# Start of a two-block transformer layer: first loads in smaller pieces and another order, with filling products on TensorE

## What was changed

The first memory tile is loaded in two halves, the mk weights in pieces of k 0, 1, 2-3, 4-5 and 6-7, and the loads are interleaved; x is loaded after the mv weights instead of before them. TensorE begins with eight products of zeros and ones, whose result is not used; VectorE sets these operands in place of GpSimd. The mk product has its own function, in which the steps of the two tiles are interleaved and each group of transposes stands just before the steps that need it. The gains (all but the memory's) and the positions are issued by ScalarE after it has squared the memory rows, and are transposed after mk; VectorE takes them after it has normalized x. Waits of the engines on GpSimd's constants are dropped or moved to where the constants are first used.

```diff
@@ semaphores
-        first_landed = [sem(f"first_landed{i}") for i in range(2)]
+        first_landed = [sem(f"first_landed{i}") for i in range(4)]
+        fill_ready = sem("fill_ready")
-        mem_landed = [sem(f"mem_landed{t}") for t in range(TT)]
+        mem_landed = [sem(f"mem_landed{i}") for i in range(3)]
@@ TensorE, project()
-                if name != "mk":
-                    wait_chunk(name)
+                wait_chunk(name)
...
-                        if name == "mk":
-                            if i % 4 == 0:
-                                wait_drained(pe, ("mem", t, i // 4))
-                            if t == 0 and i in (0, 2):
-                                pe.wait_ge(first_landed[i // 2], 16)
-                            elif (t, i) == (0, 4):
-                                wait_chunk(name)
@@ TensorE, begin
+            def fill(n):
+                for _ in range(n):
+                    nc.tensor.matmul(ACC[0][:, 0:512], zeros_h[:, :], ones_h[:, :].unsqueeze(1).broadcast_to([P, 4, P]),
+                                     start=True, stop=True)
+
+            pe.wait_ge(fill_ready, 1)
+            fill(6)
             pe.wait_ge(ident_ready, 1)
             pe.wait_ge(mem_gain_landed, 16)
             nc.tensor.transpose(ACC[1][:, 0:8], GR[0:8, :], ident[0:8, 0:8]).then_inc(mem_gain_turned, 1)
-
-            def turn_mem(t):
-                pe.wait_ge(mem_landed[t], 16)
-                for g in range(2):
-                    turn(2 * t + g, ("mem", t, g))
-
-            def turn_rest(done, total):
-                if done == 4:
-                    turn_mem(1)
-                    pe.wait_ge(gains_landed, 16 * (len(gains) - 1))
-                    nc.tensor.transpose(ACC[1][:, 512:512 + GC_N], GR[:, :], ident[0:GC_N, 0:GC_N]).then_inc(gains_turned, 1)
-
-            turn_mem(0)
-            pe.wait_ge(consts_ready, 1)
-            project("mk", R2T, after=turn_rest)
-            pe.wait_ge(gains_ready, 2)
-            project_blocks("mv", R2T, T_x, mem_sums, after=lambda done: turn_rows("x0", 0) if done == 16 else None)
+            fill(2)
+
+            def project_mk():
+
+                bank, full = acc("mk")
+                w = slot_of("mk")
+                pe.wait_ge(mem_landed[0], 16)
+                turn(0, ("mem", 0, 0))
+                for t, ks in ((0, (0, 1)), (0, (2, 3)), (0, (4, 5)), (1, (0, 1, 2, 3)), (0, (6, 7)), (1, (4, 5, 6, 7))):
+                    if (t, ks[0]) == (0, 2):
+                        pe.wait_ge(mem_landed[1], 16)
+                        turn(1, ("mem", 0, 1))
+                    elif (t, ks[0]) == (1, 0):
+                        pe.wait_ge(mem_landed[2], 16)
+                        for g in range(2):
+                            turn(2 + g, ("mem", 1, g))
+                    for i in ks:
+                        if i % 4 == 0:
+                            wait_drained(pe, ("mem", t, i // 4))
+                        if t == 0:
+                            if i in (0, 1, 2, 4):
+                                pe.wait_ge(first_landed[(0, 1, 2, 4).index(i)], 16)
+                            elif i == 6:
+                                wait_chunk("mk")
+                        mm = nc.tensor.matmul(bank[:, t * 512:(t + 1) * 512], R2T[:, i, t * P:(t + 1) * P],
+                                              w[:, i, :], start=(i == 0), stop=(i == KD - 1))
+                mm.then_inc(full, 1)
+                last_job["mk"] = "mk"
+
+            project_mk()
+            pe.wait_ge(gains_landed, 16 * (len(gains) - 1))
+            bank, full = aux(3, "gains")
+            nc.tensor.transpose(bank[:, 0:GC_N], GR[:, :], ident[0:GC_N, 0:GC_N]).then_inc(full, 1)
+            project_blocks("mv", R2T, T_x, mem_sums, after=lambda done: turn_rows("x0", 0) if done == 20 else None)
@@ SyncE
-            sp.dma_start(R1v[:, 0, :], A["mem"][0, 0:P, :]).then_inc(mem_landed[0], 16)
+            sp.dma_start(R1v[:, 0, 0:512], A["mem"][0, 0:P, 0:512]).then_inc(mem_landed[0], 16)
...
                     if c == 0:
-                        for i in range(2):
-                            sp.dma_start(dst[:, 2 * i:2 * i + 2, :], src[:, 2 * i:2 * i + 2, :]).then_inc(first_landed[i], 16)
-                        sp.dma_start(R1v[:, 1, :], A["mem"][0, P:2 * P, :]).then_inc(mem_landed[1], 16)
-                        dst, src = dst[:, 4:KD, :], src[:, 4:KD, :]
+                        load_mk(dst, src, 0, 1, first_landed[0])
+                        sp.dma_start(R1v[:, 0, 512:D], A["mem"][0, 0:P, 512:D]).then_inc(mem_landed[1], 16)
+                        load_mk(dst, src, 1, 2, first_landed[1])
+                        load_mk(dst, src, 2, 4, first_landed[2])
+                        load_mk(dst, src, 4, 6, first_landed[3])
+                        sp.dma_start(R1v[:, 1, :], A["mem"][0, P:2 * P, :]).then_inc(mem_landed[2], 16)
+                        dst, src = dst[:, 6:KD, :], src[:, 6:KD, :]
                     sp.dma_start(dst, src).then_inc(slot_landed[slot_no[c]], 16)
-                if c == 0:
+                if c == 1:
                     sp.dma_start(X3, rows(A["x"])).then_inc(x_landed, 16)
@@ GpSimd
-            g.memset(ones_h[:, :], 1.0)
-            g.memset(zeros_h[:, :], 0.0)
@@ ScalarE
             act.dma_start(*gains[0]).then_inc(mem_gain_landed, 16)
+            for i in range(2):
+                act.wait_ge(mem_landed[i], 16)
+            a_.activation(R3v[:, 0, :], R1v[:, 0, :], ACT.Square, scale=D ** -0.5, accum_out=SMALL[:, 64:65])
+            square_rows(0, R1v, R3v, [(mem_landed[2], 16)], [1])
             for dst, src in gains[1:]:
                 act.dma_start(dst, src).then_inc(gains_landed, 16)
             act.dma_start(pos_i[:, :], A["positions"][0].rearrange("(t p) -> p t", p=P),
                           allow_slow_non_contiguous=True).then_inc(pos_landed, 16)
-            act.wait_ge(consts_ready, 1)
-            act.wait_ge(mem_landed[0], 16)
-            a_.activation(R3v[:, 0, :], R1v[:, 0, :], ACT.Square, scale=D ** -0.5, accum_out=SMALL[:, 64:65])
-            square_rows(0, R1v, R3v, [(mem_landed[1], 16)], [1])
@@ VectorE
-            dve.wait_ge(consts_ready, 1)
+            v.memset(zeros_h[:, :], 0.0)
+            v.memset(ones_h[:, :], 1.0).then_inc(fill_ready, 1)
...
-            dve.wait_ge(gains_turned, 1)
-            v.tensor_copy(GC[:, 8:GC_N], ACC[1][:, 520:512 + GC_N]).then_inc(gains_ready, 1)
-            dve.wait_ge(gains_ready, 2)
...
             norm_rows(1, X3, ZTv, 2, col=66)
+            bank = wait_full(dve, "gains")
+            v.tensor_copy(GC[:, 8:GC_N], bank[:, 8:GC_N]).then_inc(free_sem("gains"), 1)
+            wait_drained(dve, "gains")
             drain_rows("x0", XT3, GC_NORM)
             combine("mv", by_rows(R1v, 512))
 
+            dve.wait_ge(consts_ready, 1)
```

More of the change, by code:

```diff
@@ L211, in two_block_layer @@
         pos_landed = sem("pos_landed")
-        first_landed = [sem(f"first_landed{i}") for i in range(2)]
+        first_landed = [sem(f"first_landed{i}") for i in range(4)]
+        fill_ready = sem("fill_ready")
         x_landed = sem("x_landed")
-        mem_landed = [sem(f"mem_landed{t}") for t in range(TT)]
+        mem_landed = [sem(f"mem_landed{i}") for i in range(3)]
         mem_gain_landed = sem("mem_gain_landed")
         mem_gain_turned = sem("mem_gain_turned")
-        gains_turned = sem("gains_turned")
         ident_ready = sem("ident_ready")
@@ L1205, in _, with load_mk @@
         def _(sp):
-            sp.dma_start(R1v[:, 0, :], A["mem"][0, 0:P, :]).then_inc(mem_landed[0], 16)
+            def load_mk(dst, src, k0, k1, landed):
+                sp.dma_start(dst[:, k0:k1, :], src[:, k0:k1, :]).then_inc(landed, 16)
+            sp.dma_start(R1v[:, 0, 0:512], A["mem"][0, 0:P, 0:512]).then_inc(mem_landed[0], 16)
             for c, (name, width, parts) in enumerate(chunks):
```

## The program it belongs to

```python


# first block (first_block), the parts that the start of the kernel works on
kv_m = (rms_norm(mem, g_mem) @ w_mem_kv).reshape(b, 256, 2, 4, 128)
k_m = rms_norm(kv_m[:, :, 0], g_kn_m)          # "mk": w_mem_kv[:, 0:512]
v_m = kv_m[:, :, 1]                            # "mv": w_mem_kv[:, 512:1024]
h = rms_norm(x, g_norm)
proj = h @ w_in                                # "cq", "small", "qi", "qa", ...
# three attentions, gates, branch products, x = x + merged @ w_out

# second block
h = h + _mixer(h, ...)
h = h + _cross_attention(h, mem_2, ...)
h = h + _hier_moe(h, ...)                      # 32 experts, w_gate/w_up (1024x512), w_down (512x1024)
```

## Where the time went without the edit

| | us |
|---|---|
| median of 3 runs | 1097.63 |
| lowest and highest run | 1097.18, 1098.91 |
| span of the profiled execution | 1099.0 |

### Profiler output for the unedited kernel

The page is one execution under the profiler, slowest core; times in us unless marked ns, Lnnn a source line. Parts: engine busy times, 40 slices in busy tenths (PEclk is TensorE's granted clock), DMA queues, the critical chain, the costliest instruction groups (busy, mean ns, idle before and its releaser), DMA issues.

```text
span 1099.0 us, 12489 instructions
## 1 busy us (share of the span) xinstructions
PE 920.8 (84%) x5001; PEld 569.8 (52%) x5001; DVE 402.6 (37%) x995; ACT 167.1 (15%) x372; POOL 243.6 (22%) x366
## 2 busy tenths in 40 slices
PE   8999999999999999999999999466475565674757
PEld 4764487889999878864445654122222121131312
DVE  4747826762234737858444343010101000010101
ACT  2123223340001021013213230000000000000000
POOL 3634044053854949910000000000000000000000
PEclk9999999999999999999999999878788887697978
DMA  9545333223545255424439569999999999999996
GB/s 320 176 142 203 104 126 113 107 88 108 195 159 191 79 209 174 153 77 154 153 124 350 220 233 395 427 428 428 429 428 428 427 428 427 426 428 428 428 419 235
DMA packets 64489, 290.38 MB, mean 264 GB/s; under 512 B 9064, under 2 KB 11951, under 8 KB 51759
## 3 DMA queue, kind: packets, MB, share of 16 engines
q1 hardware_dynamic: 57856, 204.86, 48.9%
q10 hardware_dynamic: 6574, 84.70, 18.2%
HBM read 288.51 MB, written 1.05 MB: 263 GB/s over the span
## 4 chain that ended last, share of the span: by engine, by line
PE 64%; DMA 27%; DVE 5%; issue 2%; another core or an unknown queue 1%; ACT 1%; SPq 0%; DVEq 0%; ACTq 0%
PE ACC L540 11%; PE ACC L696 10%; DMA ring<-in_w_e_down_dram 9%; PE ACC L555 9%; DMA ring<-in_w_e_up_dram 8%; PE ACC L693 7%; PE PAIR L1100 6%; PE ACC L579 5%; DMA PJ<-in_w_e_down_dram 4%; DMA PJ<-in_w_e_up_dram 4%; PE PAIR L1131 4%; PE ACC L991 3%; PE PAIR L590 2%; PE PAIR L667 1%
## 5 line engine op out<-in xcount | busy, mean ns | idle before, releaser
L1358 POOL TENSOR_TENSOR ring<-ring 128x256 f32<-128x256 f32 x272 | 204.5, 782 | 164.7 <-PE ACC L693 75.6
L1100 PE MATMUL PAIR<-ring,R 128*32 128x512 f32 x400 | 133.4, 721 | 42.5 <-issue 21.5
L555 PE MATMUL ACC<-BIG,ring 128*128 128x256 f32 (+1 forms) x464 | 103.8, 381 | 0.6 <-DVE R L1947 0.6
L555 PEld LDWEIGHTS ACC<-BIG,ring 128*128 128x128 f32 (+1 forms) x464 | 85.4, 187 | 15.5 <-issue 3.1
L2411 DVE SCALAR_TENSOR_TENSOR GB<-GB,PAIR 128x512 f32<-128x512 f32 x8 | 5.5, 687 | 232.8 <-ACT GB L1752 232.8
L1100 PE MATMUL PAIR<-R 128*32 128x512 f32 x176 | 61.4, 710 | 26.2 <-issue 15.0
L1100 PE MATMUL PAIR<-BIG,R 128*32 128x512 f32 x176 | 65.1, 752 | 20.4 <-DMA PJ<-in_w_e_up_dram 20.4
L540 PE MATMUL ACC<-ring,BIG 128*128 128x512 f32 (+2 forms) x192 | 78.1, 559 | 0.4 <-DVE R L2247 0.4
L1100 PE MATMUL PAIR<-SQE,R 128*32 128x512 f32 x112 | 61.0, 708 | 17.1 <-DMA ring<-in_w_e_up_dram 9.9
L1100 PEld LDWEIGHTS PAIR<-ring,R 128*32 128x32 f32 x400 | 31.4, 130 | 76.1 <-issue 76.1
L1131 PE MATMUL PAIR<-ring,BIG 128*32 128x512 f32 x160 | 60.3, 705 | 11.9 <-DMA R<-in_w_e_down_dram 10.7
(11 more groups left out here) (351 smaller groups left out, 1397.1 us busy)
## 6 DMA issues: line engine op xcount, KB each, us to landing
ring<-in_w_in_dram SPq DMA_DIRECT2D x20, 2048.0 KB, 7.8
ring<-in_w_e_gate_dram SPq DMA_DIRECT2D x8, 2048.0 KB, 39.3
ring<-in_w_e_up_dram SPq DMA_DIRECT2D x6, 2048.0 KB, 41.8
ring<-in_w_e_gate_dram ACTq DMA_DIRECT2D x6, 2048.0 KB, 24.5
ring<-in_w_e_up_dram ACTq DMA_DIRECT2D x5, 2048.0 KB, 21.3
ring<-in_w_ckv_dram SPq DMA_DIRECT2D x4, 2048.0 KB, 7.8
BIG<-in_w_e_down_dram SPq DMA_DIRECT2D x4, 2048.0 KB, 24.4
R<-in_w_e_gate_dram ACTq DMA_DIRECT2D x4, 2048.0 KB, 24.8
```

The costliest lines, as they stand in the source:

```text
L555: mm = nc.tensor.matmul(bank[0:m, j * S:(j + 1) * S], w[:, i, a + j * P:a + j * P + m], rhs[:, i, :], start=(i == 0), stop=(i == k - 1))
L1100: mm = nc.tensor.matmul(bank[r, :], M_xt[:, k, r], w[e][:, k, :], start=(k == 0), stop=(k == KD - 1))
L1358: ins = g.tensor_tensor(out[:, k, :], a[:, k, :], b[:, k, :], op)
```

## Forecast, written ahead of the run

TensorE was taken as the limit to about 620 us, and it also paces the expert weight loads after that. Recovering 2.43 us less about 1.3 us of waits gave about 1.2 us net: 1096.4 us, range 1094.7 to 1098.0.

## On the chip

The kernel needs nearly the same time, 0.15% more.

| | before | changed |
|---|---|---|
| median, us | 1097.20 | 1098.35 |
| lowest and highest, us | 1095.85, 1098.91 | 1097.15, 1102.45 |
| runs | 20 | 20 |
| span of the profiled execution, us | 1099.0 | 1100.7 |

The changed kernel is slower: ratio over all runs 1.0015, 95% interval 1.0009 to 1.0021, that is 1.0 to 2.3 us; the medians are 1.15 us apart. The prediction had 1096.4 us, a small gain, and a range up to 1098.0. Both profiles are of long runs: the changed kernel's is of its slowest, 1102.45 us, and the one before, with its span of 1099.0 us, is of a run of about 1100.7 us and not of one in the range of the timed runs (an estimate: in every run for which both are on record, the time is 1.7 to 1.9 us above the span).

What follows compares the result with a forecast made beforehand.

Steps and rivals of the forecast that it cites:

- late norm weights: After mk: norm weights issued near 11 to 14 us might land 2 us after the last mk product, giving 1099.0 us.
- the gap: Up to 12.87 us, where the last mk weights land: idle 0.88 us, less a 0.26 us transpose, 0.62 us recoverable.
- a faster clock and a better order: In the start up to the last mk product at 23.24 us: together they could recover 2.43 us.
- new waits: In mk: the first product and the second memory tile's products wait after their transposes, together costing about 1.3 us.
- The place of the fill: At the start: eight filling products, 0.4 us each, stand before the first transposes and end near 4.71 us; no earlier begin.
- The clock: At the start: first eight transposes and first eight mk products are slower than later ones, by 0.93 and 0.88 us.
- One for one: Whole program: a shorter start should move everything after it by almost the same time.

## Looking back

### Why the prediction was wrong

The prediction was 1096.4 us, 1.2 us faster than the 1097.63 us it started from; instead the median rose from 1097.20 to 1098.35 us, and the ratio over all runs was 1.0015 (1.0009 to 1.0021).

**Main cause: x and its transposes now come too late for the stage after mk.** Loading x behind the mv weights, with its transposes after 20 mv steps instead of 16, puts VectorE's drains of x (2.48 us) and its sums for mv (the product that follows mk, the first one) on the path to cq, the first product of x: the chain of waits leaves TensorE at the first transposes and comes back at cq, which waits 0.68 us for VectorE. From the start of mv to cq it takes 14.77 us in the changed kernel, and 13.94 with only x and its transposes put back; 13.84 before, and 14.60 with only x and its transposes made late. So this costs 0.8 us, in both directions of the test. With it put back the ratio fell from 1.0015 to 1.0006 (0.9994 to 1.0017); that interval touches both 1 and the changed kernel's, so the size of this part rests on the timelines. The prediction named late norm weights as the danger and did not follow x at all: it put nothing for it in its sum. Which half of this part costs it, the load or the place of the transposes, was not tried apart. The changed kernel's timeline speaks for either: at 33.48 us the transposes did not wait for x, which was normalized at 33.0, so the wait at cq there comes from their late place; and at the old place, reached near 31.8, they would have waited about 1.2 us for x (an estimate, 33.0 - 31.8).

**The norm weights were not the danger.** The prediction feared that they would land after mk and stall it. Their transpose followed mk without a wait, at 24.55 us. It now stands alone on the path, for 0.20 us; before, its 0.26 us lay in a gap of 0.88 us in which TensorE waited for weights anyway. The prediction's sum had allowed for that: of the gap it counted only 0.62 us as time to be won. With the small step in mv that goes with the new order (13.94 against 13.84) the two are 0.3 us. Together with late x this part is steady, 1.13 us, about the measured difference of the medians, 1.15 us, and of the lowest runs, 1.30 us.

**The start won little or nothing, against 1.2 us forecast.** The step that failed is the sum: 2.43 us that a faster clock and a better order would recover, less 1.3 us of new waits (1.13 us by these terms, taken as 1.2).

- The new waits were right: 0.86 and 0.35 us for drains, in every run with the new order.
- The place of the fill was right: the first half tile's transposes began at 4.91 us behind it, 3.65 without it. Each filling product took 0.46 us (2.74 / 6).
- The clock was mis-sized twice. In the old order the slow products cost nothing: with the fill alone on the kernel before, transposes and first products were 1.31 us faster, and TensorE waited for the last mk weights all the same, 0.91 us instead of 0.69; the ratio was 0.9998 (0.9987 to 1.0008). In the new order their speed counts, but the fill did not secure it: the first four transposes still took 0.265 us each (1.06 / 4; 0.13 later), and in the changed kernel's profile the products of k 0 and 1 and the next four transposes were slow too, up to 10.95 us.
- All pieces were taken to land in time. With memory tile and mk weights in the finest pieces, the piece with step k 1 came late: TensorE idled for it in all three profiles with such pieces (in the changed kernel its weight load waited 1.05 us). Joined into larger ones, with x first, mk waited for no weights and ended at 22.60 us, 0.64 earlier than before. Less the 0.20 us of the norm weights' transpose, which the forecast had counted in, that is 0.44 us: little more than a third of the 1.2. Most of what is missing is the first four transposes, slow even there (0.98 us, against 0.52 for four later ones), and the begin at 4.91 instead of 4.71 us. At cq 0.34 us was left, and the ratio was 1.0000 (0.9988 to 1.0012).

So mk ended 1.31 us late in the changed kernel's profile, and 0.24 us early (23.00) with x first, where TensorE's instructions up to there are the same. The 1.31 us is not what every execution loses; what the start costs on average stays open within these two.

**One for one held up to 506 us.** The prediction expected a shift of the start to move the whole program. In the seven profiles other than the one before, cq started between 0.46 us earlier and 3.41 us later than before, and a product near 506 us was shifted by the same, within 0.1 us. In the changed kernel the 2.44 us lost at cq were 2.46 us at the last expert product; over other pairs the end varies by more than that (below). The times roughly follow the start of cq, each read from one profile: with the fill alone 36.62 us (ratio 0.9998), with x first and larger pieces 36.74 (1.0000), before 37.08, with x first 37.13 (1.0006), with late x alone 37.57 (1.0004), with the old pieces 38.51 (1.0016), changed 39.52 (1.0015), without the fill 40.49 (1.0020).

### What to carry to other kernels

When one load is put ahead of another, follow the one that was pushed back to its consumer as well, and ask which engines are busy by then; here x arrived while GpSimd slowed VectorE, and its transposes went to a place that left VectorE no slack. Slow time ahead of a wait for data is no reserve: look at what ends the wait before counting a faster clock. Smaller pieces need not come earlier: here only the first ones did, so look at when each needed piece lands.

### What the runs showed of the hardware

- Here the first loads landed later in finer pieces. In the changed kernel 256 KB of k 1 took 6.1 us from issue to landing, and TensorE waited for it; as 512 KB of k 0-1, in the kernel with larger pieces, it took 4.8 us and TensorE waited for nothing. Part of this is the order of issue: k 1 was issued fourth, at 2.20 us, and k 0-1 second, at 1.26. The rate was lower too: from 4 to 5 and from 5 to 6 us the DMA queues moved 244 and 211 GB/s in the changed kernel, and 408 and 397 with larger pieces. Why the rate was lower was not found.
- The moment at which TensorE's products and weight loads become fast differs between executions of the same start. Weight loads of TensorE in the changed kernel and then in the kernel with x first: two take 0.65 us in the one and 0.30 in the other at the same place, the pace of the lower and the higher of the two levels (1.2 and 2.4 GHz). The granted clock that the profile shows is 1.00 for this stretch in both, so the level is read from durations here. Both had the fill from 1.21 us and the same drain wait; in the first the rise came only after the wait for k 1.

```profile
8.38 0.65 PEld L770 LDWEIGHTS ACC<-ring,R 128*128 128x128 f32 x2 [1.05 <-DMA ring<-in_w_mem_kv_dram]
```

```profile
7.99 0.30 PEld L770 LDWEIGHTS ACC<-ring,R 128*128 128x128 f32 x2 [0.88 <-DMA ring<-in_w_mem_kv_dram]
```

The Trainium skill, "TensorE: Matmul & The Clock Gate", Part 1, says that the number of slow products at the start changes from run to run of one kernel. These two profiles, of two kernels that start alike, agree.

- The end of the program varies more than the change: from the start of cq to the last expert products it took 1054.67 us before and 1054.69 in the changed kernel (1091.75 - 37.08, 1094.21 - 39.52), but 1051.29 with x first (1088.42 - 37.13). Over all eight profiles it is 1050.6 to 1051.5 us in five, and 1054.1 to 1054.7 in three (before, changed, and without the fill). Single spans can't show an effect of 1 us here; stage times and medians can. Six of the changed kernel's 20 runs took over 1100 us, and 2 of 76 of the kernel before; whether the change makes a long end more frequent, and how much of the ratio that is, no run shows.
